# From the key and query projection to attention: staging buffers, head loads, engine meeting and table load

**Profiler page.** The page is one execution under the profiler, slowest core; times in us unless marked ns, Lnnn a source line. Parts: engine busy times, 40 slices in busy tenths (PEclk is TensorE's granted clock), DMA queues, the critical chain, the costliest instruction groups (busy, mean ns, idle before and its releaser), DMA issues.

```text
span 1449.0 us, 24378 instructions
## 1 busy us (share of the span) xinstructions
PE 1209.5 (83%) x7344; PEld 1042.3 (72%) x7344; DVE 787.4 (54%) x1114; ACT 681.9 (47%) x1079; POOL 210.9 (15%) x360
## 2 busy tenths in 40 slices
PE   3892999999368999999789999998999299999930
PEld 3881787878266998778568888888998188787730
DVE  4446766765364322222168888884222656656827
ACT  4231766765364231221167777774013167566722
POOL 4002111111351220000000011010001111111026
PEclk9995899999779999999989999999999599999975
DMA  8812989985582354445655444522302189798837
GB/s 287 269 59 67 383 288 347 331 338 194 222 303 80 90 180 127 150 127 150 175 147 143 131 139 121 143 89 98 124 30 88 58 326 347 241 336 304 340 123 287
DMA packets 114952, 281.89 MB, mean 195 GB/s; under 512 B 15216, under 2 KB 48624, under 8 KB 114800
## 3 DMA queue, kind: packets, MB, share of 16 engines
q1 hardware_dynamic: 100576, 229.41, 46.7%
q0 software_dynamic: 14080, 50.34, 10.1%
q10 hardware_dynamic: 144, 0.52, 0.1%
HBM read 274.99 MB, written 74.45 MB: 241 GB/s over the span
## 4 chain that ended last, share of the span: by engine, by line
PE 74%; DVE 7%; issue 5%; ACT 4%; DMA 4%; POOL 3%; SPq 2%; ACTq 0%; DVEq 0%; POOLq 0%
PE ps L404 18%; PE ps L406 17%; PE ps L405 17%; PE ps L1519 5%; PE ps L1759 3%; PE ps L1746 2%; PE ps L1775 2%; POOL yg L758 2%; PE ps L1747 2%; PE ps L1776 2%; PE ps L1534 2%; DMA xn_d<-xn 2%; DVE w_lo L381 1%; PE ps L1784 1%; ACT w_hi L378 1%
## 5 line engine op out<-in xcount | busy, mean ns | idle before, releaser
L381 DVE TENSOR_TENSOR w_lo<-raw,w_hi 128x2048 fp32r<-128x2048 f32 x70 | 159.7, 2289 | 54.1 <-ACT w_hi L378 49.2
L404 PE MATMUL ps<-w_hi,xT_hi 128*128 128x512 f32 x368 | 153.6, 417 | 16.6 <-DVE xT_lo L1236 9.7
L378 ACT ACTIVATE w_hi<-raw 128x2048 fp32r<-128x2048 f32 x66 | 125.9, 1914 | 67.0 <-DMA raw<-in_w_up 36.0
L406 PE MATMUL ps<-w_hi,xT_lo 128*128 128x512 f32 x368 | 147.0, 400 | 0.0
L405 PE MATMUL ps<-w_lo,xT_hi 128*128 128x512 f32 x368 | 145.8, 396 | 0.0
L1429 DVE TENSOR_REDUCE neg_max<-ps 128x1 f32<-128x1024 f32 (+7 forms) x128 | 96.6, 756 | 39.3 <-PE ps L1748 26.5
L1060 ACT ACTIVATE group_hi<-ps 128x512 fp32r<-128x512 f32 (+2 forms) x192 | 87.7, 491 | 55.5 <-PE ps L1759 55.4
L1437 DVE TENSOR_TENSOR group_lo<-ps,group_hi 128x512 fp32r<-128x512 f32 (+2 forms) x192 | 100.5, 551 | 13.4 <-ACT group_hi L1060 11.8
L404 PE MATMUL ps<-hT_hi,w_hi 128*128 128x512 f32 x256 | 100.4, 392 | 2.1 <-issue 2.1
L406 PE MATMUL ps<-hT_hi,w_lo 128*128 128x512 f32 x256 | 99.7, 390 | 0.0
L405 PE MATMUL ps<-hT_lo,w_hi 128*128 128x512 f32 x256 | 99.7, 390 | 0.0
(11 more groups left out here) (228 smaller groups left out, 3142.7 us busy)
## 6 DMA issues: line engine op xcount, KB each, us to landing
raw<-in_w_gate SPq DMA_DIRECT2D x76, 512.0 KB, 4.1
raw<-in_w_up SPq DMA_DIRECT2D x76, 512.0 KB, 5.2
raw<-in_w_down SPq DMA_DIRECT2D x76, 512.0 KB, 7.4
y_d<-y SPq DMA_DIRECT2D x46, 512.0 KB, 9.3
raw_third<-in_w_gate SPq DMA_DIRECT2D x32, 512.0 KB
raw_third<-in_w_up SPq DMA_DIRECT2D x32, 512.0 KB
raw_third<-in_w_down SPq DMA_DIRECT2D x32, 512.0 KB
xn_d<-xn SPq DMA_DIRECT2D x16, 512.0 KB, 2.6
```

Of the source, the lines that this page charges most:

```text
L378: act.activation(w_hi[:, s, :], raw_at(s, which, L), ACT.Copy).then_inc(hi_done[s], 1)
L381: dve.tensor_tensor(w_lo[:, s, :], src, w_hi[:, s, :].bitcast(F32), ALU.subtract).then_inc(lo_done[s], 1)
L404: pe.matmul(o, a_hi, b_hi, start=first, stop=False)
L406: return pe.matmul(o, a_lo, b_hi, start=False, stop=last)
```

**Timings so far.**

| what | value |
|---|---|
| median of three runs | 1454.13 us |
| the profiled execution, its own time | 1451.13 us |
| its span | 1449.0 us |
| PE busy over the span | 1209.5 us (83%) |
| DVE / ACT busy | 787.4 us (54%) / 681.9 us (47%) |
| projection of keys and queries, 526 to 700 us | PE busy 171.86 of 174.00 us |
| DMAs issued from 690 to 735 us | `raw<-in_w_o` 512 KB each; a head's six are 256 or 272 KB; `v_head` 512 KB; a tile's stores 256, 128 and 128 KB |
| `raw<-in_w_o` from 670 to 730 us, issue to landing | 4.3 / 5.9 / 16.3 us (min / median / max) |
| `w_lo<-raw,w_hi` on DVE, last before attention | starts at 724.08 us, takes 2.29 us |
| the first two maxima of attention on DVE | start at 728.80 us, 1.82 us for both |
| first exponential | starts at 731.42 us |
| granted clock of PE, 720 to 736 us / 736 to 740 us | 0.50 / 0.97 |

**Reference program.**

```python
# B=1, S=1024, D=1024, 16 heads of 64; layer 0: pooling mixer + MoE, layer 1: attention + MoE, float32
def shared_kv(h, kv_norm, w_k, w_v, w_f, b_f):
    hn = rmsnorm(h, kv_norm)
    k = (hn @ w_k).reshape(B, S, 16, 64).transpose(0, 2, 1, 3)
    v = (hn @ w_v).reshape(B, S, 16, 64).transpose(0, 2, 1, 3)
    F = jnp.cumsum(jax.nn.log_sigmoid(hn @ w_f + b_f), axis=1).transpose(0, 2, 1)
    return k, v, F

def forgetting_attention(xn, w_q, w_o, k, v, F):      # in blocks of 128 queries
    q = (xn @ w_q).reshape(B, S, 16, 64).transpose(0, 2, 1, 3)
    s = q_block @ k.T * 64 ** -0.5 + F[t] - F[s]
    s = where(k_pos <= q_pos, s, -1e30)
    o = softmax(s) @ v
    return o @ w_o                                     # then residual, MoE, final rmsnorm
```

**Patch.** The projection's stores get four buffers of their own (`kq_stage`, in memory that held the residual stream) in place of two, and ACT waits for the store of four tiles earlier. The values of the heads take the place of the old `stage`; head 1 and the transposed probabilities move to other regions. After tile 27 SP loads head 0, the values of head 0, head 1 and the values of head 1, ahead of the weight chunk `PROJ[14]` and the stores of tiles 28 to 31. The meeting of the engines ahead of attention is gone; PE waits for head 0 and for the tiles that occupy its banks. ACT runs one small exponential before attention's first. `x_in` is merged into `h_moved`.

```diff
     heads_mem = [pack([(f"{n}_{q}", [P, S], F32R) for n in ("q1", "q2", "k1", "k2")], at_, at_ + 2 * CH * 4)
-                 for q, at_ in enumerate((RAW0 + 4 * CH * 4, R[1]))]
+                 for q, at_ in enumerate((RAW0 + 4 * CH * 4, R[0]))]
     v_stage = at("v_stage", [P, 4, 4, 2, HD], F32R, R[0])
-    v_head = [at(f"v_head{q}", [P, T, 2 * HD], F32R, R[0] + q * T * 2 * HD * 4) for q in range(2)]
+    kq_stage = at("kq_stage", [P, 4, 2, 512], F32R, R[0] + 4 * 4096)
+    v_head = [at(f"v_head{q}", [P, T, 2 * HD], F32R, STAGE0 + q * T * 2 * HD * 4) for q in range(2)]
...
-    kq_out = [sem("kq_out0"), sem("kq_out1")]
+    kq_out = [sem(f"kq_out{q}") for q in range(4)]
...
                     sp.dma_start(full[2 * i:2 * i + 2, :, cols].rearrange("h d n -> (h d) n"),
-                                 stage[:, 2 * par + jf, :].bitcast(F32)).then_inc(kq_out[par], 16)
+                                 kq_stage[:, q, jf, :].bitcast(F32)).then_inc(kq_out[q], 16)
...
                 if c == 6:
-                    for q in range(2):
-                        sp.wait_ge(kq_out[q], 48 * 14)
+                    for q in range(4):
+                        sp.wait_ge(kq_out[q], 48 * 5)
+                        sp.wait_ge(v_out[q], 16 * T)
                     sp.wait_ge(f_out, 128)
                     sp.wait_ge(ones_out, 64)
                     sp.wait_ge(lo_done[PROJ[13][0]], PROJ[13][1] + 1)
-                    load_head(sp, 0, 0)
-                    for q in range(4):
-                        sp.wait_ge(v_out[q], 16 * T)
                     for q in range(2):
+                        load_head(sp, q, q)
                         load_values(sp, q, q)
             proj_load(sp, 15)
 
-            for q in range(2):
-                sp.wait_ge(kq_out[q], 48 * 16)
-            sp.wait_ge(barrier, 4 * 1)
-            load_head(sp, 1, 1)
+            for q in range(4):
+                sp.wait_ge(kq_out[q], 48 * 8)
...
             act.wait_ge(kq_ps, n + 1)
-            if n >= 2:
-                act.wait_ge(kq_out[n % 2], 48 * (n // 2))
+            if n >= 4:
+                act.wait_ge(kq_out[n % 4], 48 * (n // 4))
             elif n == 0:
-                act.wait_ge(f_out, 128)
+                for t in range(4, T):
+                    act.wait_ge(h_moved[t], 32)
+                act.wait_ge(xhat_done, T)
...
-        meet(act, "act")
+        act.activation(row_sum[:, 1, 1, 0:1], halfneg[:, 0:1], ACT.Exp)
...
+            if i == 4 and first:
+                for q in range(4):
+                    act.wait_ge(kq_out[q], 48 * 8)
...
-        meet(dve, "dve")
...
-        meet(pe, "pe")
 
         def scores(hd, hpar, i, first):
             if i == 0:
                 pe.wait_ge(head_in[hpar], 48 * (hd - hpar) + 96)
+            if first:
+                pe.wait_ge(kq_lo_done, 30 + min(i, 2))
```

More of the change, by code:

```diff
@@ L97, in trunk @@
     future_bf = small("future_bf", [P, P], BF16)
+    STAGE0 = small_at[0]
     stage = small("stage", [P, 4, 512], F32R)
@@ L172, in trunk @@
     heads_mem = [pack([(f"{n}_{q}", [P, S], F32R) for n in ("q1", "q2", "k1", "k2")], at_, at_ + 2 * CH * 4)
-                 for q, at_ in enumerate((RAW0 + 4 * CH * 4, R[1]))]
+                 for q, at_ in enumerate((RAW0 + 4 * CH * 4, R[0]))]
     v_stage = at("v_stage", [P, 4, 4, 2, HD], F32R, R[0])
-    v_head = [at(f"v_head{q}", [P, T, 2 * HD], F32R, R[0] + q * T * 2 * HD * 4) for q in range(2)]
+    kq_stage = at("kq_stage", [P, 4, 2, 512], F32R, R[0] + 4 * 4096)
+    v_head = [at(f"v_head{q}", [P, T, 2 * HD], F32R, STAGE0 + q * T * 2 * HD * 4) for q in range(2)]
     o_tok = at("o_tok", [P, T, D], F32, R[2])
     probs = at("probs", [P, 2, S], F32, RAW0 + 2 * CH * 4)
[L178 to L183, removed]
+    (hi3, lo3, hi1, lo1, *oT_raw) = pack(
+        [("group_hi3", [P, 8, 2 * P], F32R), ("group_lo3", [P, 8, 2 * P], F32R), ("group_hi1", [P, 4, 2 * P], F32R),
+         ("group_lo1", [P, 4, 2 * P], F32R), ("oT_raw0", [P, 4 * P], F32), ("oT_raw1", [P, 4 * P], F32)],
+        R[1], R[1] + 7 * 4096)
+    (hi2, lo2, hi0, lo0) = pack(
+        [("group_hi2", [P, 6, 2 * P], F32R), ("group_lo2", [P, 6, 2 * P], F32R), ("group_hi0", [P, 2, 2 * P], F32R),
+         ("group_lo0", [P, 2, 2 * P], F32R)], R[0] + 4 * 4096, R[0] + REG)
+    group_hi, group_lo = (hi0, hi1, hi2, hi3), (lo0, lo1, lo2, lo3)
     o_pair = pack([(f"o_pair{s}", [P, 4, 2 * HD], F32) for s in range(2)], R[1] + 7 * 4096, R[1] + REG)
@@ L214, in trunk @@
     consts = sem("consts")
-    x_in = [sem(f"x_in{t}") for t in range(T)]
     mix_in = sem("mix_in")
@@ L598, in _ @@
         for t in range(T):
-            sp.dma_start(h0[:, t, :], x[0, t * P:(t + 1) * P, :]).then_inc(x_in[t], 16)
+            sp.dma_start(h0[:, t, :], x[0, t * P:(t + 1) * P, :]).then_inc(h_moved[t], 16)
             if t == 0:
@@ L656, in _ @@
                     n = 4 * c + u
-                    i, par = n // 2 % 8, n % 2
+                    i, q = n // 2 % 8, n % 4
                     half = n % 2
@@ L663, in _ @@
                     sp.dma_start(full[2 * i:2 * i + 2, :, cols].rearrange("h d n -> (h d) n"),
-                                 stage[:, 2 * par + jf, :].bitcast(F32)).then_inc(kq_out[par], 16)
+                                 kq_stage[:, q, jf, :].bitcast(F32)).then_inc(kq_out[q], 16)
                     for z in range(2):
                         sp.dma_start(aug[2 * i + z, 0:HD, cols],
-                                     stage[HD * z:HD * z + HD, 2 * par + ja, :].bitcast(F32)).then_inc(kq_out[par], 16)
+                                     kq_stage[HD * z:HD * z + HD, q, ja, :].bitcast(F32)).then_inc(kq_out[q], 16)
                 if c == 6:
-                    for q in range(2):
-                        sp.wait_ge(kq_out[q], 48 * 14)
+                    for q in range(4):
+                        sp.wait_ge(kq_out[q], 48 * 5)
+                        sp.wait_ge(v_out[q], 16 * T)
                     sp.wait_ge(f_out, 128)
@@ L814, in _ @@
                 .then_inc(v_out[n % 4], 16)
-        meet(pool, "pool")
         def add_halves(hd, s):
@@ L945, in _ @@
         for t in range(T):
-            act.wait_ge(x_in[t], 16)
+            act.wait_ge(h_moved[t], 16)
             act.activation(pool_x[:, t, :], h0[:, t, :], ACT.Square, accum_out=sumsq[:, t:t + 1]).then_inc(sq_done, 1)
@@ L989, in v_copy @@
                 for i in range(2):
-                    act.wait_ge(h_moved[i], 16)
+                    act.wait_ge(h_moved[i], 32)
                 act.wait_ge(xhat_done, 2)
@@ L1029, in _ @@
             act.wait_ge(kq_ps, n + 1)
-            if n >= 2:
-                act.wait_ge(kq_out[n % 2], 48 * (n // 2))
+            if n >= 4:
+                act.wait_ge(kq_out[n % 4], 48 * (n // 4))
             elif n == 0:
-                act.wait_ge(f_out, 128)
+                for t in range(4, T):
+                    act.wait_ge(h_moved[t], 32)
+                act.wait_ge(xhat_done, T)
             scale = 1.0 if n < 16 else HD ** -0.5
-            act.activation(stage[:, 2 * (n % 2), :], ps[:, n % 4, :], ACT.Copy, scale=scale).then_inc(kq_hi_done, 1)
+            act.activation(kq_stage[:, n % 4, 0, :], ps[:, n % 4, :], ACT.Copy, scale=scale).then_inc(kq_hi_done, 1)
             if n % 4 == 3 and hi_next < 15:
@@ L1414, in _ @@
             scale = 1.0 if n < 16 else HD ** -0.5
-            dve.scalar_tensor_tensor(out=stage[:, 2 * (n % 2) + 1, :], in0=ps[:, n % 4, :], scalar=scale,
-                                     in1=stage[:, 2 * (n % 2), :].bitcast(F32), op0=ALU.mult, op1=ALU.subtract)\
+            dve.scalar_tensor_tensor(out=kq_stage[:, n % 4, 1, :], in0=ps[:, n % 4, :], scalar=scale,
+                                     in1=kq_stage[:, n % 4, 0, :].bitcast(F32), op0=ALU.mult, op1=ALU.subtract)\
                .then_inc(kq_lo_done, 1)
@@ L1493, in _ @@
                         oT_lo_(t + 2)
-                    dve.wait_ge(h_moved[t], 32)
+                    dve.wait_ge(h_moved[t], 48)
                 if c == 3 and t >= 1:
```

**After the run.** Change in run time: +0.26%.

The changed kernel took 1457.86 us (median of 8 runs, 1456.77 to 1460.29) against 1454.35 us for the kernel before in the same series (8 runs, 1451.7 to 1457.12): ratio 1.0026, 95% interval 1.0014 to 1.0038. It is slower by a quarter of a per cent. The profiled execution took 1456.77 us, its span is 1454.9 us; before, 1451.13 and 1449.0.

The account below looks back on a forecast made before the run. PE was taken to bound the projection, unchanged; at the seam to attention, 2 us (0.4 to 4) gained less 1 to 2.5 us of clock was given as about 1 to 2 us net: 1452.3 us, range 1446.5 to 1456.5.

Parts of the forecast that it names:

- the earlier exponential: Start of attention: first exponential near 729.4 us against 731.4 before, a gain of 2 us (0.4 to 4).
- The old stall goes, and that isn't the gain: Projection-attention seam: without ACT's 15.3 us store wait, scores start at about 716; the gain is 2 us, not 11.
- Attention is gated by the split of chunk 14: Start of attention: DVE's first maximum follows chunk 14's low part, ACT's exponential its high part; gain 2 us, not 11.
- It now lands near 724 (722 to 725.5): Load queue before attention: chunk 14, behind head 1's 1.57 MB at 239 GB/s, lands 6.6 us later than about 718.6.
- way to a larger gain: Loads before attention: DMA engines moving them at nearer 300 GB/s would make the gain 5 us or more.
- The cold clock: Start of attention: PE idles from about 718 to 730, some 6 us more busy work at half clock, costing 1 to 2.5 us.
- The early table load: Before the first exponential: the 1.28 us table load is hidden beside chunk 14's split and the maximum.
- The last stores move nothing: Attention's step four: the wait for the projection's last stores changes no time.
- The way to slower: Start of attention: chunk 14 lands at 726 or later, cold clock lasts ten microseconds, giving 1457 us; slower had chance 0.16.

**Why the prediction was wrong.**

Forecast was a gain of 1 to 2 us at the seam between projection and attention, 1452.3 us in a range of 1446.5 to 1456.5, with chances of 0.37 for faster, 0.47 for no change and 0.16 for slower. Measured: 1457.86 us, ratio 1.0026 (1.0014 to 1.0038). The direction was the least likely of the three, and the time lies 1.4 us above the range. The forecast's own terms don't add up to its gain either: 2 us gained by the earlier exponential, less 1 to 2.5 us for the clock, is between a gain of 1 us and a loss of 0.5.

**The main cause.** The changed kernel is slower because weight chunk 14, a chunk that attention doesn't use but whose split stands ahead of attention on ScalarE and VectorE, is now loaded behind head 1, and lands at 729.86 us. Everything waits for it: ScalarE 14.45 us, TensorE 19.83 us. ScalarE starts on the chunk 7.71 us later than before, 3.80 us are won back behind it, and the first exponential starts at 735.34 us in place of 731.42. With chunk 14 loaded first and all else as changed, the kernel took 1443.98 us, 0.64% less than before the change; with head 1 alone put back behind the chunk, 1444.61 us, 0.58% less. The chunk came as late as it did because two of a head's six transfers, those of 68 partitions, held it up far beyond their share of the bytes: with them cut into 64 and 4 partitions, and the order as changed, the kernel took 1448.45 us, 0.36% less than before.

**The old stall goes, and that isn't the gain.** Right. The wait of 15.30 us for tile 28's store and the meeting behind it ended as forecast ("about 716"): the first score starts at 715.04 us, 11.4 us earlier. Of this 2.4 us arrive, the time that VectorE's first maximum had waited for the scores.

**Attention is gated by the split of chunk 14.** Right, and it is why removing 11 us of idle TensorE time didn't bring 11 us. With the split alone moved behind attention, the first exponential starts at 718.82 us, although the chunk is loaded as late as in the changed kernel.

**"It now lands near 724 (722 to 725.5)".** This is the term that failed. I took the 1.57 MB of head 1 over the mean rate of full DMA engines, 239 GB/s, and got 6.6 us (the six transfers are 1568 KB, so rather 6.7). It cost 11.07 us: 718.79 us for the landing with head 1 out of the way, 729.86 with it ahead. The mean rate supposes that all sixteen engines carry each transfer. Two of a head's six cover 68 partitions (272 KB each), and the windows show a DMA share of 0.25 and 0.26 from 720 to 724 us, while everything waits: as much as four engines at work. With those transfers of both heads cut into 64 and 4 partitions, same bytes, same order, the chunk lands 23.3 us after the first load is issued and not 32.5; from 720 to 724 us the share is 1.07, and the kernel took 1448.45 us, ratio 0.9964 (0.9951 to 0.9978). Whether the chunk waited for bytes on the fullest engines or for SyncE, which was held up while it issued the chunk (6.52 us for its second half), the runs don't separate; the cut removes both. The forecast's way to a larger gain, loads at nearer 300 GB/s, didn't come either: the changed kernel moved 210 GB/s at a share of 1.00 from 700 to 712 us. From 729.86 the rest of the sum holds: 1.91, 2.29 and about 1.1 us give the first exponential at 735.2, and it is at 735.34.

The Trainium skill, "DMA: Bandwidth & Descriptors", section "Why a DMA increments its semaphore by 16 and not by 1", states the split: a DMA of this kind uses the largest number of engines, up to 16, that divides the slowest dimension (of size above 1) of both its source and its destination, and always the lowest-numbered ones. For 68 partitions that is 4; for 64 it is 16. The share of 0.25 and the run with the cut agree. By that rule, as an estimate from the transfer sizes here, a head puts 136 KB more on each of four engines beside the 64 KB that each of the sixteen carries for the other four transfers. 200 KB in the 11.07 us measured is 18.5 GB/s for an engine, in line with the 73 and 98 GB/s of four engines in the windows (18 and 24 GB/s each). By the same estimate the cut takes 96 KB a head off those four, 192 KB for both heads, and the landing came 9.2 us sooner, 21 GB/s. The estimate that was needed was the load of the fullest engine, not of the queue.

**The cold clock would cost 1 to 2.5 us.** Wrong in size. The granted clock did fall, to 0.54 from 718 to 720 us and 0.50 behind that (1.2 GHz), and stood at 0.98 only from 742 us, where before it was at 0.86 already from 736 to 737. Counted from the first exponential that is 2 us more at half clock, not 6: TensorE started again at 736.69 us and was at half clock for some 5 us, not the ten of before. But from the first exponential to the last output transposes attention takes 258.01 us (735.34 to 993.35) against 257.99 before (731.42 to 989.41). The extra 2 us cost nothing that can be seen in that sum; up to step four of head 0 they were 0.2 us (12.39 us from the first exponential, 12.19 before). That isn't so everywhere. With the split of chunk 14 moved behind attention there was a second stretch at 0.50, from 737 to 743 us, and from step four's copy to the first copy of attention's output passed 7.97 us (736.21 to 744.18), against 5.60 before and 5.58 in the changed kernel. How much of these 2.4 us is the clock, and how much the engines filling up again behind a wait, no run separates.

**The early table load.** Right: its 1.28 us stood between the maximum and the first exponential before, and now runs from 731.78 us beside VectorE's low part, which ends at 734.09. The Trainium skill, "ScalarE: Activation LUTs", section "What ACT_TABLE_LOAD costs", gives about 1283 ns for the load, and the trace agrees with 1.28 us. The early load and the scores that are ready sooner are what the change wins back behind the late chunk, 3.80 us in all. No run takes the early load out alone.

**The last stores move nothing.** Right in the changed kernel, but only because attention starts so late there. With the split alone moved behind attention the first exponential starts at 718.82 us, before those stores have landed, and the wait for them at step four costs 5.95 us.

**The way to slower.** The sentence on it named the right place ("chunk 14 lands at 726 or later") and about the right time, 1457 us, but that time was luck. A landing at 726 puts the first exponential at 731.3 us, no later than before, so that all of its 3 us came from a clock cost that wasn't there; the real loss came from a landing 4 us later still. Its chance of 0.16 was too low: the estimate of landing rested on a mean rate, with no look at how evenly the engines were filled, and an error of 2 us in it was enough to turn the sign.

**What to carry to other kernels.**

Before moving a load forward in a queue, list what stands behind it and which of that gates the next stage, even by program order alone: here a prefetch for the second head overtook a weight chunk that two engines had to split before they could touch attention. Price a queue by its fullest DMA engine and not by its mean rate: here two transfers of 68 partitions for each head filled a few engines, what was issued behind them waited, and cutting them into 64 and 4 partitions brought the landing 9.2 us forward at the same bytes. And when a stall is removed, ask at once what the same engines wait for next; here it was a DMA 14 us away, and, once nothing waited for that, a store 6 us away.

**What the runs showed that I had not expected.**

- For a good part of everybody's waiting most DMA engines were idle: share 0.25 and 0.26 from 720 to 724 us in the changed kernel, and 0.37 from 715 to 718, while from 724 to 730 us it was 0.94. In the kernel before, too, the share was 0.33, 0.28, 0.26 and 0.19 in the four microseconds from 717 to 721 us, where its own 15.30 us wait ended.
- SyncE stood still meanwhile. The second half of chunk 14 took 6.52 us to issue and the store behind it 6.43 us; with the 68-partition transfers cut, the chunk's two issues took 1.90 us together and the store 3.35. While the store was being issued the share was at 0.25 from 720 us on, so the engines that had finished got nothing new. What in the queue holds the issue back no run here takes apart.
- In the kernel with the transfers cut, the same queue moved 387 GB/s at a share of 1.07 from 720 to 724 us and 234 GB/s at a share of 0.99 from 700 to 712 us: a share near 1.0 said that the engines were busy, not what they could move. The first stretch held weight chunks and stores, the second the loads of the heads; which property of a transfer makes the difference wasn't tested.
